# Modulation rows spread through memory instead of by TensorE, with an earlier weight queue and a reordered first slot

## The chip, the cores and the metric

One Trainium2 chip, 8 cores, one program on all of them. Each core works on one prompt sequence of 2048 rows and on 16 single-row samples. The metric is the device time of the slowest core in microseconds.

## The reference

One layer of a hybrid decoder, cut to what the change touches:

```
mod = silu(c) @ w_ada + b_ada            # 6 vectors of 1024: shift_m, scale_m, gate_m, shift_f, scale_f, gate_f
h = rmsnorm(x, g_mix) * (1.0 + scale_m) + shift_m
proj = h @ w_in                          # q, k, v, g_ret, x_lru, g_lru, 512 columns each
...                                      # rotary on q and k, retention in chunks of 128 rows, causal conv + RG-LRU
mix = concat([ret_out, lru_out]) @ w_out
x = x + gate_m * mix
h = rmsnorm(x, g_ffn) * (1.0 + scale_f) + shift_f
u = h @ w_up_conv ; gv = h @ w_up_gate
f = (gelu(causal_dwconv(u)) * gv) @ w_down
x = x + gate_f * f                       # then a final rmsnorm
```

The prompt has one c per core, so each of the six vectors is one row of 1024 numbers that multiplies or is added to every row of x. The 16 samples have a c each and use the vectors in another layout.

## The kernel before

Rows of x lie on partitions, 128 at a time: 16 tiles T of 128 rows by 1024 columns. All waits are written out by hand as semaphores. Every engine has its own program, a fixed list of operations; `F` counts the fills of each PSUM bank, so that "free5 reaches x(T)" means that ACT has emptied bank 5 after tile T.

The start. SP (queue q1 in the profile) loads c, the small vectors, the identity, x tiles 0 to 3, the first rope table `tab`, x tile 4, the mask and the samples' `xsT`. POOL (queue q0) loads weights with a cast from float32 to bf16: four pieces of `w_ada` (`pool_load_ada`, L1737), then w_in pieces 0, 1, the two small gate matrices `wr` and `wi`, and w_in 4, 5, 2, 3 (`pool_load_win`, L1741). For each w_ada piece hb TensorE runs 32 small matmuls (`pe_ada`, L564), DVE adds the bias (`modT`, L1246). The vectors then lie across partitions (feature k*128+p at partition p). What multiplies tiles must be the same row on all partitions: `pe_row` (L572) multiplies a broadcast column with the identity in float32, 4 blocks for each half of 512 columns, and ACT copies the bank to SBUF (`act_row`, L979). Rows `sh_row`, `gs_row` are made so at the start, `gate_m` in slots 2 and 3, the feed-forward shift and scale in slot 11 (into the same `sh_row`, `gs_row`), `gate_f` in feed-forward step (0, 15).

Tiles 0 to 3 are squared on ACT, scaled and shifted on DVE (L1258, L1229), transposed on TensorE (`pe_x`, L586) and copied by ACT into `hT` (L993). From tile 4 on the chain is: SP loads `xt`, ACT squares it, POOL makes rstd (L1752), DVE scales it, POOL shifts it into `h` (`pool_shift`, L1760). SP may load the next tile only when this one is shifted.

The mixer is 16 slots, one for each tile T: the two gate matmuls of the slot before (`pe_L2`, L615 and L617), q and k (`pe_qk`, L594), output and state of the tile before (L677 to L683), two matmul groups of the RG-LRU branch (`pe_L1`, L606), transposes of x tile T+4, transposes of the rotated q and k (L716), value and gate (L594), the output projection of tile T-5 (L707), the retention transposes of tile T-2 (L693), background work of the samples and the later w_ada pieces (`pe_bg`), and the scores (L666). DVE rotates q and k with the table of the tile (`dve_rope`, L1288 to L1292). Slots 0 and 1 are merged: tile 1's q/k and L1 run at the end of slot 0. There is one table buffer. Slots 11 to 14 also update the samples' retention states in four groups (L788, L795).

The feed-forward has 4 stages of 512 rows; a stage is 22 steps m of an up matmul (L842) and a gate matmul (L846), and then the down projection (L874), whose results DVE multiplies with `gate_f`. In stage 0 the weights arrive while it runs.

The lines around the change that words can't say:

```
    for T in range(4):                       # POOL, ahead of its first weight load
        e.wait_ge(xsem(S, T), 16)
    for hb in range(4):
        pool_load_ada(e, G, B, S, F, hb)
...
    if tau + 1 < NT:                         # SP, in slot tau
        e.wait_ge(S["rot"], tau + 1)
        e.dma_start(out=B["tab"][:], in_=G["c_rope"][cols(tau + 1)]).then_inc(S["d_tab"], 16)
```

Of the kernel before, what the change touches and what calls it, by code (L numbers as in the profile page):

```python
# [597 lines left out]
def pe_L1(e, B, S, F, i):  # L598
    s, c = divmod(i, 4)
    hT = B["hT%d" % (s % 2)]  # L600
    e.wait_ge(S["free5"], F.up("5", "x", 4 * s + 3))
    for j, bank in ((4, "2"), (5, "3")):
        e.wait_ge(S["d_win%d" % j], 16)
        pe_fill(e, S, F, bank, "L1", i)
        for kc in range(8):
            m = e.matmul(B["ps" + bank][:, :], B["win%d" % j][:, kc, cols(c)], hT[:, kc, :], start=kc == 0, stop=kc == 7)  # L606
        m.then_inc(S["full" + bank], 1)
# [12 lines left out]
def pe_slot(e, B, S, F, tau):  # L620
# [7 lines left out]
    if T != 1:  # L628
        pe_L1(e, B, S, F, T)
    pe_x(e, B, S, F, tau + 4)  # L630
    pe_qkT(e, B, S, F, T)
# [100 lines left out]
def pe_bg(e, B, S, F, tau):  # L732
# [3 lines left out]
    if tau == 1:  # L736
        e.wait_ge(S["cst"], 1)
        e.wait_ge(S["s_sq"], 1)
        pe_sum(e, B, S, F, "3", "ss1", B["s_sq"])
    if tau in (2, 3):  # L740
        e.wait_ge(S["free" + ada_bank(2 + tau)], ada_up(F, 2 + tau))
        pe_row(e, B, S, F, "3", ("gm", tau - 2), tau - 2, lambda k: B["modT"][:, 2, k, 16:17])
# [27 lines left out]
    if tau == 11:  # L770
        for half in range(2):
            e.wait_ge(S["free" + ada_bank(6 + half)], ada_up(F, 6 + half))
            pe_row(e, B, S, F, "5", ("fsh", half), half, lambda k: B["modT"][:, 3, k, 16:17])
        e.wait_ge(S["gsf"], 1)
        for half in range(2):
            pe_row(e, B, S, F, "5", ("fgs", half), half, lambda k: B["gsf"][:, k:k + 1])
# [116 lines left out]
def pe_ffn_bg(e, B, S, F, s, m):  # L893
    if (s, m) == (0, 15):
        for half in range(2):
            e.wait_ge(S["free5"], F.up("5", "ada", 10 + half))
            pe_row(e, B, S, F, "5", ("gf", half), half, lambda k: B["modT"][:, 5, k, 16:17])
# [1213 lines left out]
```

## Time and profile before

| | us |
|---|---|
| median of 3 runs | 964.68 (964.6 to 1066.43) |
| the profiled execution, its own time | 964.82 |
| its span, core 3 | 962.9 |
| spans of the eight cores | 951.1 to 962.9 |
| TensorE busy | 854.6 (89%) |
| VectorE (DVE) busy | 566.9 (59%) |
| ScalarE (ACT) busy | 428.2 (44%) |
| GpSimd (POOL) busy | 284.4 (30%) |

The span runs from the first to the last instruction of the slowest core. The longest of the runs, 1066.43, is one in which part of the chip was slowed and is not used. Slots begin at about 62 us, the feed-forward at about 430, the down projection of stage 0 at about 558.

### The profile page before, as it was taken

The numbers are of one execution on the slowest core, as the hardware profiler recorded it, in microseconds if no ns is written. First come the engines' busy times: TensorE is split into PE (matmuls) and PEld (weight loads), VectorE is DVE, ScalarE is ACT, GpSimd is POOL, SyncE is SP. The second block draws the span as 40 slices with busy tenths as digits, with TensorE's granted clock in tenths as the row PEclk, the third lists the DMA queues.
The fourth block names the chain that finished last, engine by engine and source line by source line (L and its number), as shares of the span: only waits on it lengthen the run. The fifth ranks groups of instructions, "written<-read, shape, count | busy, mean of one in ns | idle before, by whom it ended". The sixth has DMA issues, their size and how long they took to land.

```text
span 962.9 us, 16208 instructions; the slowest of 8 cores (951.1 to 962.9 us)
## 1 busy us (share of the span) xinstructions
PE 854.6 (89%) x5244; PEld 426.5 (44%) x5244; DVE 566.9 (59%) x1001; ACT 428.2 (44%) x719; POOL 284.4 (30%) x400
## 2 busy tenths in 40 slices
PE   0457788999888889999999889999999999999996
PEld 0433454454444444444445554444444444444442
DVE  0063698878888687675464422576426763366643
ACT  3023779778586475572233312344324433243310
POOL 3121656545457454361114022011231103300000
PEclk9997899999899998888889889999999999999999
DMA  8999864474535365699999943310152002330002
GB/s 190 173 179 184 151 163 89 94 164 138 118 107 132 73 171 153 171 172 145 198 243 179 169 101 66 88 44 1 28 132 83 25 1 67 87 103 29 1 28 83
DMA packets 51906, 108.94 MB, mean 113 GB/s; under 512 B 10336, under 2 KB 20208, under 8 KB 50544
## 3 DMA queue, kind: packets, MB, share of 16 engines
...
## 4 chain that ended last, share of the span: by engine, by line
PE 72%; DVE 11%; DMA 7%; issue 6%; POOL 2%; ACT 1%; DVEq 0%; SPq 0%; POOLq 0%; ACTq 0%
PE ps L842 16%; PE ps L846 16%; PE ps L874 14%; PE ps L594 9%; PE ps L707 6%; DMA sb_wada<-w_ada 3%; PE ps L606 2%; PE ps L788 2%; DMA sb_tab<-c_rope 1%; DVE sb_m L1288 1%; DVE sb_rot L1292 1%; DMA sb_xe<-xp 1%; PE ps L586 1%; PE ps L929 1%; PE ps L572 1%
## 5 line engine op out<-in xcount | busy, mean ns | idle before, releaser
L842 PE MATMUL ps<-sb_hT,sb_wc 128*128 128x512 bf16 x704 | 172.3, 389 | 1.2 <-DVE sb_ac L1561 1.2
L846 PE MATMUL ps<-sb_hT,sb_wg 128*128 128x512 bf16 x704 | 172.1, 389 | 0.0
L1561 DVE SCALAR_TENSOR_TENSOR sb_ac<-ps,sb_vfm,sb_ac 128x511 f32<-128x511 f32 (+1 forms) x176 | 131.8, 749 | 56.0 <-ACT sb_ac L1137 39.4
L594 PE MATMUL ps<-sb_win,sb_hT 128*128 128x512 bf16 x512 | 129.6, 411 | 9.5 <-DVE sb_m L1290 5.2
L846 PEld LDWEIGHTS ps<-sb_hT,sb_wg 128*128 128x128 bf16 x704 | 69.8, 100 | 88.0 <-issue 20.2
L842 PEld LDWEIGHTS ps<-sb_hT,sb_wc 128*128 128x128 bf16 x704 | 69.9, 100 | 87.1 <-issue 19.8
L1136 ACT ACTIVATE sb_ucar<-ps 128x2 f32<-128x2 f32 x88 | 15.2, 172 | 200.0 <-PE ps L842 199.8
L874 PE MATMUL ps<-sb_wdn_hi,sb_aT 128*128 128x512 bf16 x448 | 103.0, 382 | 0.0
L1597 DVE TENSOR_TENSOR sb_yt<-ps,sb_gate_f 128x512 f32<-128x512 f32 x32 | 21.8, 690 | 109.8 <-PE ps L874 61.9
L1760 POOL TENSOR_TENSOR sb_h<-sb_xt,sb_sh_row 128x1024 bf16<-128x1024 f32 x28 | 68.7, 2454 | 58.6 <-DVE sb_xt L1258 43.3
L594 PEld LDWEIGHTS ps<-sb_win,sb_hT 128*128 128x128 bf16 x512 | 51.6, 104 | 77.7 <-issue 38.6
L1137 ACT ACTIVATE sb_ac<-ps,sb_vfm 128x512 f32<-128x512 f32 x88 | 68.1, 773 | 0.2 <-issue 0.2
L874 PEld LDWEIGHTS ps<-sb_wdn_hi,sb_aT 128*128 128x128 bf16 x448 | 44.1, 99 | 53.5 <-issue 1.6
L606 PE MATMUL ps<-sb_hT,sb_win 128*128 128x512 bf16 x256 | 60.7, 391 | 2.4 <-DMA sb_win<-w_in 2.4
L874 PE MATMUL ps<-sb_wdn_lo,sb_aT 128*128 128x512 bf16 x256 | 61.9, 386 | 0.5 <-DVE sb_s_xn L1633 0.5
L1571 DVE TENSOR_TENSOR sb_aT<-sb_ac,ps 128x512 bf16<-128x512 f32 x88 | 59.7, 678 | 1.6 <-ACT sb_ac L1143 1.6
L1143 ACT ACTIVATE sb_ac<-sb_ac 128x512 f32<-128x512 f32 x88 | 55.3, 629 | 7.8 <-DVE sb_ac L1561 7.8
L1964 POOL TENSOR_SCALAR sb_ms<-sb_ss 128x1 f32<-128x1 f32 x16 | 3.0, 186 | 173.6 <-ACT sb_junk L1191 149.3
L993 ACT ACTIVATE sb_hT<-ps 128x1024 bf16<-128x1024 bf16 x32 | 32.9, 1029 | 46.7 <-PE ps L586 44.7
L1191 ACT ACTIVATE sb_junk<-sb_yt 128x1024 bf16<-128x1024 f32 x13 | 13.7, 1057 | 85.4 <-DMA sb_yt<-x_scr 50.9
L1750 POOL TENSOR_SCALAR sb_ms<-sb_ss 128x1 f32<-128x1 f32 x32 | 7.8, 243 | 133.3 <-ACT sb_aT L988 69.9
L564 PE MATMUL ps<-sb_scT,sb_wada 128*128 128x17 bf16 x384 | 11.7, 172 | 36.2 <-DMA sb_wada<-w_ada 34.5
...
## 6 DMA issues: line engine op xcount, KB each, us to landing
...
sb_tab<-c_rope SPq DMA_DIRECT2D x16, 512.0 KB, 7.3
sb_xt<-x_scr SPq DMA_DIRECT2D x16, 512.0 KB, 3.9
yp<-sb_yt SPq DMA_DIRECT2D x15, 512.0 KB, 4.8
sb_xt<-xp SPq DMA_DIRECT2D x12, 512.0 KB, 5.4
sb_win<-w_in POOLq DMA_DIRECT2D x6, 1024.0 KB, 48.2
sb_x1t<-xp POOLq DMA_DIRECT2D x12, 512.0 KB, 6.4
x_scr<-sb_x1t SPq DMA_DIRECT2D x12, 512.0 KB, 6.5
```

What stands on the lines that cost most here:

```text
L594: i = e.matmul(ps, hT[:, kc, cols(T % 4)], B["win%d" % j][:, kc, :], start=kc == 0, stop=kc == 7)
L606: m = e.matmul(B["ps" + bank][:, :], B["win%d" % j][:, kc, cols(c)], hT[:, kc, :], start=kc == 0, stop=kc == 7)
L707: i = e.matmul(B["ps" + bank][:, :], lhsT, B["wout"][:, kc, cols(cb, 512)], start=kc == 0, stop=kc == 7)
L842: i = e.matmul(B["ps" + bu][:, :], wc[:, c, kc, :], B["hT0"][:, kc, :], start=kc == 0, stop=kc == 7)
L846: i = e.matmul(B["ps" + bg][:, :], wg[:, c, kc, :], B["hT0"][:, kc, :], start=kc == 0, stop=kc == 7)
L874: i = e.matmul(B["ps" + bank][:, :], B["aT"][:, m, cols(t)], wdn(B, m)[:, cols(cb, 512)], start=m == order[0], stop=m == order[-1])
L993: e.activation(norm_out(B, T)[:, :, cols(T % 4)], B["ps5"][:, :].bitcast(BF16).rearrange("p (k t) -> p k t", k=8), AF.Copy).then_inc(S["fr ...
L1137: e.activation(B["ac%d" % (m % 3)][:], B["ps" + bu][:, :], AF.Identity, bias=B["vfm"][:, cfb + m:cfb + m + 1], scale=B["vfm"][:, cfw + m * ...
L1143: e.activation(B["ac%d" % ((m - 1) % 3)][:], B["ac%d" % ((m - 1) % 3)][:], AF.Gelu_apprx_tanh).then_inc(S["u_gelu"], 1)
L1561: i = e.scalar_tensor_tensor(ac[:, sh:512], B["ps" + bu][:, 0:512 - sh], B["vfm"][:, o:o + 1], ac[:, sh:512], ALU.mult, ALU.add)
L1571: e.tensor_tensor(B["aT"][:, m - 1, :], B["ac%d" % ((m - 1) % 3)][:], B["ps" + bg][:, :], ALU.mult).then_inc(S["free" + bg], 1)
L1760: e.tensor_tensor(B["h"][:], B["xt"][:], B["sh_row"][:], ALU.add).then_inc(S["hh"], 1)
```

## The change

1. The rows gate_m, feed-forward shift, feed-forward scale and gate_f are no longer made by `pe_row` and `act_row`. SP stores the 1024 numbers of `modT` (or `gsf`) to a small array in memory (`row_scr`) and loads the row from there to all 128 partitions. The stores stand in SP's slots 3, 8, 8 and 12; the loads in slot 4 (gate_m), slot 11 (the two feed-forward rows, behind the x1 store) and at the end of `sp_tail` (gate_f).
2. POOL's wait for x tiles 0 to 3 ahead of its first weight load is gone.
3. A second table buffer `tab1` (in the place of gate_m) is loaded at the start, for tile 1; the table of tile 2 is loaded in slot 1. TensorE's order in slot 0 is new.
4. Square, rstd and scaling of x tile 5 move from after the value/gate matmuls of slot 0 to before them.
5. The samples' first norm moves to the start: the square of `xsT` on ACT ahead of the copies of the first rows, the sum on TensorE (bank 7) between w_ada pieces 1 and 2, the norm on DVE ahead of slot 0. Formerly they lay in slots 1 and 2.
6. The retention transposes of tiles 0 and 1 use bank 3 instead of 6.

```diff
@@ allocate
     at(gm, "gate_m", [128, D])
     at(gm, "gate_f", [128, D])
+    at(gm, "tab1", [128, 2, 8, 64])
@@ sp_program
     e.dma_start(out=B["tab"][:], in_=G["c_rope"][cols(0)]).then_inc(S["d_tab"], 16)
+    e.dma_start(out=B["tab1"][:], in_=G["c_rope"][cols(1)]).then_inc(S["d_tab1"], 16)
@@ sp_slot
-    if tau + 1 < NT:
-        e.wait_ge(S["rot"], tau + 1)
+    if 1 <= tau < NT - 1:
+        e.wait_ge(S["rot"], tau + 1 if tau >= 2 else 1)
         e.dma_start(out=B["tab"][:], in_=G["c_rope"][cols(tau + 1)]).then_inc(S["d_tab"], 16)
     if 6 <= tau:
         sp_store_x1(e, G, B, S, tau - 6)
+    if tau == 3:
+        e.wait_ge(S["free2"], ada_up(F, 5))
+        sp_store_row(e, G, S, 0, B["modT"][:, 2, :, 16], "d_gm")
+    if tau == 4:
+        e.wait_ge(S["rot"], 2)
+        sp_load_row(e, G, S, 0, B["gate_m"], "d_gm")
+    if tau == 8:
+        e.wait_ge(S["free2"], ada_up(F, 7))
+        sp_store_row(e, G, S, 1, B["modT"][:, 3, :, 16], "d_fsh")
+        e.wait_ge(S["gsf"], 1)
+        sp_store_row(e, G, S, 2, B["gsf"][:], "d_fgs")
+    if tau == 11:
+        e.wait_ge(S["hs"], NT)
+        sp_load_row(e, G, S, 2, B["gs_row"], "d_fgs")
+        e.wait_ge(S["hh"], NT - 4)
+        sp_load_row(e, G, S, 1, B["sh_row"], "d_fsh")
+    if tau == 12:
+        e.wait_ge(S["free5"], ada_up(F, 11))
+        sp_store_row(e, G, S, 3, B["modT"][:, 5, :, 16], "d_gf")
@@ end of sp_tail, and new
+    for bank in out_banks(NT - 1):
+        e.wait_ge(S["free" + bank], F.up(bank, "O", NT - 1))
+    sp_load_row(e, G, S, 3, B["gate_f"], "d_gf")
+def sp_store_row(e, G, S, r, src, sem):
+    e.dma_start(out=G["row_scr"][r].rearrange("(k p) -> p k", p=128), in_=src, allow_slow_non_contiguous=True).then_inc(S[sem], 16)
+def sp_load_row(e, G, S, r, dst, sem):
+    e.wait_ge(S[sem], 16)
+    e.dma_start(out=dst[:], in_=G["row_scr"][r].partition_broadcast(128)).then_inc(S[sem], 16)
@@ pe_program, after the shift row of piece 1
+            if hb == 1:
+                e.wait_ge(S["cst"], 1)
+                e.wait_ge(S["s_sq"], 1)
+                pe_sum(e, B, S, F, "7", "ss1", B["s_sq"])
@@ pe_slot
     if T == 0:
+        pe_L1_half(e, B, S, F, 0, 0)
+        pe_x(e, B, S, F, 4)
         pe_qk(e, B, S, F, 1)
+        pe_L1_half(e, B, S, F, 0, 1)
+        pe_qkT(e, B, S, F, 0)
         pe_L1(e, B, S, F, 1)
@@ pe_bg, act_bg, pe_ffn_bg, act_ffn_bg: all pe_row and act_row of gm, fsh, fgs, gf removed
@@ act_program
     for T in range(4):
         act_square(e, B, S, F, T, B["he%d" % T][:])
+    e.wait_ge(S["d_xs"], 16)
+    e.activation(B["s_sq"][:], B["xsT"][:], AF.Square).then_inc(S["s_sq"], 1)
     for bank, half in (("2", 0), ("3", 1)):
         act_row(e, B, S, F, bank, "sh", half, B["sh_row"])
@@ dve_program, after the four early tiles
+    e.wait_ge(S["s_rs"], 1)
+    dve_s_norm(e, B, S, "xsT", 0, "g_mix", c).then_inc(S["s_h"], 1)
@@ dve_slot
-    dve_scale(e, B, S, F, tau + 4)
     if T != 1:
+        dve_scale(e, B, S, F, tau + 4)
         dve_rope(e, B, S, F, T)
...
     if T == 0:
         dve_rope(e, B, S, F, 1)
         dve_conv(e, B, S, F, 1, c)
+        dve_scale(e, B, S, F, 5)
@@ pool_program
-    for T in range(4):
-        e.wait_ge(xsem(S, T), 16)
     for hb in range(4):
         pool_load_ada(e, G, B, S, F, hb)
...
     for T in range(4):
         pool_rr(e, B, S, F, T, c)
+    e.wait_ge(S["free7"], F.up("7", "ss1"))
+    e.tensor_tensor(B["s_rs"][:], B["s_ms"][:], B["nhalf"][:], ALU.pow).then_inc(S["s_rs"], 1)
```

## Rows read from the trace of the kernel before

**Rows 1.** Spans and granted clock of the cores

```profile
core 3: 962.9 us, clock 0.944
```

**Rows 2.** Timeline of TensorE, start; and one row of its waits

```profile
45.51 1.01 PE L564 MATMUL ps<-sb_scT,sb_wada 128*128 128x17 bf16 x32 [3.04 <-DMA sb_wada<-w_ada]
61.55 5.23 PE L594 MATMUL ps<-sb_win,sb_hT 128*128 128x512 bf16 x16
70.88 2.87 PE L606 MATMUL ps<-sb_hT,sb_win 128*128 128x512 bf16 x8 [2.38 <-DMA sb_win<-w_in]
87.39 5.93 PE L594 MATMUL ps<-sb_win,sb_hT 128*128 128x512 bf16 x16 [5.16 <-DVE sb_m L1290]
100.35 1.01 PE L586 MATMUL ps<-sb_identb,sb_h 128*128 128x128 bf16 x8 [5.19 <-POOL sb_h L1760]
110.14 0.38 PE L615 MATMUL ps<-sb_xcb,sb_wr 128*128 128x512 bf16 x1
119.95 0.61 PE L586 MATMUL ps<-sb_identb,sb_h 128*128 128x128 bf16 x8 [1.64 <-POOL sb_h L1760]
...
PE ps L617 <- ACT sb_catr L1047: 3.5, 3, 1.6
```

**Rows 3.** Timelines of POOL, SP, ACT and DVE, start

```profile
14.59 2.35 POOL L1737 DMA_DIRECT2D sb_wada<-w_ada  x4 [13.25 <-DMA sb_xe<-xp]
...
7.17 0.69 SPq L364 DMA_DIRECT2D sb_xsT<-xsT  x1
...
49.52 0.60 ACT L979 ACTIVATE sb_gs_row<-ps 128x512 f32<-128x512 f32 x1 [6.35 <-PE ps L572]
104.60 1.04 ACT L993 ACTIVATE sb_hT<-ps 128x1024 bf16<-128x1024 bf16 x1
...
84.72 1.23 DVE L1288 TENSOR_TENSOR sb_m<-ps,sb_tab 128x1024 f32<-128x1024 f32 x1 [11.17 <-DMA sb_tab<-c_rope]
130.98 1.79 DVE L1503 TENSOR_TENSOR sb_s_hT<-sb_s_xn,sb_modT 128x128 bf16<-128x128 f32 x1
```

**Rows 4.** DMA issues, KB, us to landing; the w_in loads by tile

```profile
sb_xsT<-xsT SPq DMA_DIRECT2D x1, 64.0 KB, 10.0
sb_tab<-c_rope SPq DMA_DIRECT2D x1, 512.0 KB, 13.8
...
L1741 POOL DMA_DIRECT2D sb_win<-w_in x6: 590/626/648, 16.9 to 20.5; - x6
DMA to landing us min/median/max: 33.6/48.2/65.0
```

**Rows 5.** DMA queues by window: 3 to 15, 26 to 45, 70 to 82 us

```profile
q1 hardware_dynamic: 1028, 3.09, 91.2%
...
q0 software_dynamic: 446, 3.26, 102.0%
...
q0 software_dynamic: 227, 1.68, 81.0%
q1 hardware_dynamic: 225, 0.86, 21.2%
```

**Rows 6.** Timeline of TensorE, slots 11 and 12, feed-forward step 15

```profile
310.06 1.11 PE L572 MATMUL ps<-sb_ident,sb_modT 128*128 128x128 f32 x8
...
317.91 3.65 PE L788 MATMUL ps<-sb_s_S,sb_s_QM 128*16 128x128 f32 x32 [0.61 <-ACT sb_gs_row L979]
325.16 4.82 PE L594 MATMUL ps<-sb_win,sb_hT 128*128 128x512 bf16 x16
...
520.29 1.13 PE L572 MATMUL ps<-sb_ident,sb_modT 128*128 128x128 f32 x8 [0.84 <-ACT sb_gate_f L979]
```

**Rows 7.** The g_final row load; last up weights; a wait on core 5

```profile
DMA to landing us min/median/max: 6.2/6.2/6.2
...
sb_wg<-w_upg POOLq DMA_DIRECT2D x1, 512.0 KB, 21.6
...
PE ps L842 <- DMA sb_wg<-w_upg: 10.3, 1, 10.3
```

More of the change, by code:

```diff
@@ L348, in out_banks, with ret_bank @@
     return LAST_BANKS[n % 3], LAST_BANKS[(n + 1) % 3]
+def ret_bank(T):
+    if T < 2:
+        return "3"
+    return "0" if T == NT - 1 else "6"
 def sp_program(e, G, B, S, F):
@@ L598, in pe_L1, with pe_L1_half @@
 def pe_L1(e, B, S, F, i):
+    for half in range(2):
+        pe_L1_half(e, B, S, F, i, half)
+def pe_L1_half(e, B, S, F, i, half):
     s, c = divmod(i, 4)
     hT = B["hT%d" % (s % 2)]
+    j, bank = ((4, "2"), (5, "3"))[half]
     e.wait_ge(S["free5"], F.up("5", "x", 4 * s + 3))
[L602 to L607, printed above, removed]
+    e.wait_ge(S["d_win%d" % j], 16)
+    pe_fill(e, S, F, bank, "L1", i)
+    for kc in range(8):
+        m = e.matmul(B["ps" + bank][:, :], B["win%d" % j][:, kc, cols(c)], hT[:, kc, :], start=kc == 0, stop=kc == 7)
+    m.then_inc(S["full" + bank], 1)
 def pe_L2(e, B, S, F, i):
@@ L627, in pe_slot @@
         pe_o_kv(e, B, S, F, tau - 1)
[L628 to L631, printed above, removed]
     if T == 0:
+        pe_L1_half(e, B, S, F, 0, 0)
+        pe_x(e, B, S, F, 4)
         pe_qk(e, B, S, F, 1)
+        pe_L1_half(e, B, S, F, 0, 1)
+        pe_qkT(e, B, S, F, 0)
         pe_L1(e, B, S, F, 1)
+    else:
+        if T != 1:
+            pe_L1(e, B, S, F, T)
+        pe_x(e, B, S, F, tau + 4)
+        pe_qkT(e, B, S, F, T)
     e.wait_ge(S["free01"], F.up("01", "qk", 1 if T == 0 else T))
@@ L698, in pe_O @@
     s, t = divmod(T, 4)
-    retb = "0" if T == NT - 1 else "6"
+    retb = ret_bank(T)
     e.wait_ge(S["free" + retb], F.up(retb, "retT", T))
@@ L735, in pe_bg @@
         pe_ada(e, B, S, F, ADA_SLOT[tau])
[L736 to L742, printed above, removed]
     if 4 <= tau <= 7:
@@ L769, in pe_bg @@
         i.then_inc(S["full5"], 1)
[L770 to L776, printed above, removed]
 SKV_BANK = ["4", "5", "6", "4"]
@@ L893, in pe_ffn_bg @@
 def pe_ffn_bg(e, B, S, F, s, m):
[L894 to L897, printed above, removed]
     if (s, m) == (0, 8):
@@ L965, in act_program @@
         act_x(e, B, S, F, T)
-    e.wait_ge(S["d_xs"], 16)
-    e.activation(B["s_sq"][:], B["xsT"][:], AF.Square).then_inc(S["s_sq"], 1)
     for tau in range(NT):
@@ L1065, in act_slot @@
         act_L1(e, B, S, F, 1)
+        act_square(e, B, S, F, 5, B["h"][:])
     e.wait_ge(S["full0"], F.up("0", "vg", T))
@@ L1107, in act_bg @@
         e.activation(B["s_m"][:], B["s_m"][:], AF.Sqrt, scale=-0.25, bias=B["quarter"][:, 0:1]).then_inc(S["s_m"], 1)
-    if tau == 11:
-        e.wait_ge(S["hs"], NT)
-        e.wait_ge(S["hh"], NT - 4)
-        for half in range(2):
-            act_row(e, B, S, F, "5", "fsh", half, B["sh_row"])
-        for half in range(2):
-            act_row(e, B, S, F, "5", "fgs", half, B["gs_row"])
 def act_ffn(e, B, S, F, c):
@@ L1194, in act_ffn_bg @@
 def act_ffn_bg(e, B, S, F, s, m):
-    if (s, m) == (0, 15):
-        for bank in out_banks(NT - 1):
-            e.wait_ge(S["free" + bank], F.up(bank, "O", NT - 1))
-        for half in range(2):
-            act_row(e, B, S, F, "5", "gf", half, B["gate_f"])
     if (s, m) == (0, 12):
@@ L1254, in dve_scale @@
     if T == NT:
-        e.wait_ge(S["free5"], F.up("5", "fgs", 1))
+        e.wait_ge(S["d_fgs"], 32)
     e.wait_ge(S["rr"], T + 1)
@@ L1280, in dve_rope @@
     e.wait_ge(S["full01"], F.up("01", "qk", T))
-    e.wait_ge(S["d_tab"], 16 * (T + 1))
+    if T == 1:
+        e.wait_ge(S["d_tab1"], 16)
+    else:
+        e.wait_ge(S["d_tab"], 16 * max(T, 1))
+    tab = B["tab1"] if T == 1 else B["tab"]
     if T >= 1:
@@ L1379, in dve_ret @@
     if t >= 2:
-        e.wait_ge(S["full6"], F.up("6", "retT", t - 2))
+        e.wait_ge(S["full" + ret_bank(t - 2)], F.up(ret_bank(t - 2), "retT", t - 2))
     e.tensor_tensor(B["ret%d" % (t % 2)][:], B["gn"][:], B["sg%d" % (t % 2)][:], ALU.mult).then_inc(S["ret"], 1)
@@ L1757, in pool_shift @@
     e.wait_ge(S["hs"], T + 1)
+    if T == NT:
+        e.wait_ge(S["d_fsh"], 32)
     if T >= 5:
```

29 lines of the change are left out of this document (11 added, 18 removed).

## The prediction

> **What bounds the kernel now.** I read the spans of the cores first. The time is that of core 3, and its profiled execution took 964.82 us: a span of 962.9 us [rows 1] and 1.9 us around it, which is 0.14 us above the median of the runs, so a sum made on this trace can be set against 964.8. Then the busy rows of the page: TensorE is busy for 89% of the span, and in the 40 slices it is at 8 or 9 tenths nearly everywhere except in the first four slices, that is, before 96 us. Time must therefore be looked for in the start and in the few places where TensorE itself does work that the change takes out. So I read the chain of waits and the timeline of TensorE for the first 175 us, then everything that stands between the matmuls of slot 11 and of feed-forward step 15.
>
> The start is a chain of transfers. The first 32 small w_ada matmuls wait for the weights, the last of the four pieces is there at 45.5 us, its row is copied at 49.5, the first full matmuls run from 61.55 [rows 2, 3]. POOL issues its weights only at 14.6 us, because it waits for the four x tiles [rows 3]. From there the queue of POOL never runs dry: the six w_in pieces are issued from 16.9 to 20.5 and land 33.6 to 65.0 us later, so the first is there at 50.5 and the last (value/gate, second half) at 85.5 [rows 4]. DVE needs the second rope table, whose load waits for the first rope, takes 13.8 us and keeps DVE idle for 11.2; TensorE's value/gate matmuls therefore start at 87.4 and end at 93.3 (5.93 us for 16, at half clock) [rows 2, 3, 4]. Slot 1 then loses 5.2 us to x tile 5, slot 2 loses 1.6 to tile 6 [rows 2].
>
> **The queues.** This is the fact the start depends on. With only SP's queue at work 1028 packets went in 12 us; with only POOL's 446 (nearly all 8 KB) in 19 us, 23.5 per us. When both had work, 70 to 82 us, they moved 227 and 225: one packet of each in turn, whatever its size, 18.9 of each per us [rows 5]. A packet of SP (4 KB of a tile, or 512 bytes of a small table) pays for an 8 KB packet of POOL.
>
> **Part 1: POOL no longer waits for x.** Its queue then starts at about 1.4 us instead of 14.6, which is when SP's queue starts on x. Gain, if the lines pooled their bytes: rival A. By the equal counts the x tiles, not the weights, are slowed. What decides is xsT: the change moves its square (ACT, formerly after the x copies, with nothing behind it) ahead of the copies of the shift and scale rows, and moves the sum of it on TensorE between w_ada piece 1 and piece 2. So the four row copies and pieces 2 and 3 all stand behind the xsT load. Now it is issued at 7.2 us and lands 10.0 later, at 17.2 [rows 3, 4]. After the change it is the ninth of SP's 128-packet transfers: 4 x tiles, table 0, table 1 (new), x tile 4, mask, xsT, 1152 packets. Against them POOL has 768 packets of 8 KB (4 w_ada, 2 w_in), 256 small ones (wr, wi), then w_in again. Starting at 4.4 us: 768/18.9 = 40.6 us, some 5 us for the 256 small pairs, 128/18.9 = 6.8 us: xsT at 57 us. From there in order: square 0.3, sum 1.9, piece 2 1.0, modT and gsm 0.9, row 2.05, piece 3 1.0, 0.9, row 2.05, copy 0.6 (durations as in the same steps of pieces 2 and 3 now): the last copy ends at 67.9 where it now ends at 50.1, 17.8 us later. Piece 3 itself has been there since about 31.
>
> **Part 2: own table for tile 1, first matmuls reordered.** Everything after the copy up to the first matmuls moves with it: 61.55 + 17.8 = 79.4. By then the weights have landed (POOL's queue ends near 75, since it started 13 us earlier and shares with the same SP bytes), so the 2.4 us wait for the sixth piece [rows 2] and the 11.2 us table wait [rows 3] are gone. TensorE: q/k of tile 0 5.0 (cold, as now) to 84.4, half of the conv/gate matmuls 1.9, x4 0.8, q/k 1 3.5, other half 1.7, transposes 0.5, conv/gate of tile 1 3.5, value/gate 3.5 at full clock: end at 99.7 against 93.3 now, 6.4 later. The sample's norm (four small DVE operations, about 1.2 us) goes ahead of the scaling of tile 4; tile 4 is needed at 86 and ready at 83, so it is hidden; with that cover gone it costs 1.2.
>
> **Part 3: slot 1.** The square, rstd and scaling of tile 5 are done before the slot, the 5.2 us wait goes [rows 2]. What is late next is ACT: from the end of value/gate (93.3) to the end of the copy of tile 5 (105.6) it is busy without pause [rows 3]; of these 12.3 us the square (1.1) and a 1.0 us wait for TensorE leave, about 10.3 remain. Bank 5 is free again then, so the gate matmuls of slot 1, now at 110.1 [rows 2], come at 99.7 + 10.4 = 110.1: the 6.4 us are paid back, the fp32 sum (1.8) and half-clock matmuls inside this window are cover. SP no longer loads a table in slot 0; that of tile 2 is issued behind x tile 6, at about 103, and has the 15 us to rope 2. Slot 2: x tile 6 is asked for 3 us later relative to this chain than now, between 0 and 2.5 us lost; DVE loses the norm, which runs from 129.97 to 132.7, its last operation stretched to 1.79 [rows 3], a gain of 2.7. DVE and POOL set slots 2 to 4 (their operations follow each other without gaps there), so the two gate_m row products, and the two 1.6 us waits of TensorE for the catr copy in bank 6 [rows 2] that bank 3 removes, gain nothing: taken at 0, at most 5. I take the loss of tile 6 at 2.2, near its upper end, since its load then shares the lines with more. Start in all: 0 + 2.7 - 2.2 = 0.5 us gained.
>
> **Part 4: slot 11.** The four fp32 row products and the waits for their copies run on TensorE from 310.06 to 317.91 with the scores between them (0.4, and 0.6 wait) [rows 6]; DVE stands idle for 7.0 us meanwhile. Without them the scores start at 310.1 and the sample group at 311.0, when its 1 MB state lands (issued 301.8, 9.2 us): 6.9 us. Right behind, the clock is at half for 3.4 us and q/k takes 4.8 instead of 3.6 [rows 6]; without the sparse stretch in front I count 1.2 gained, bounds 0 and 1.2. The loads of both rows are issued on SP behind the x1 store, at about 307 to 311 in today's time, 2.1 us each to issue; the only broadcast row now landed in 6.2 us [rows 7], the table of that slot in 9.6. They are there at 316 to 321; the scaling of tile 16 asks at 320, its shift at 324. Cost 0, at most 1.
>
> **Part 5: feed-forward step 15.** Two row products with a 0.84 wait [rows 6], 2.85 us in all. Against it stand 128 more packets (gate_f) on a transfer system that is full from 412 to 555 us: an SP packet's own time is 21.2% of 16 engines' 12 us over 225 packets, 0.18 us [rows 5], so 128 of them on 16 engines are 1.4 us. The weights of step 20 land 21.6 us after 510.8, at 532.4 [rows 7], and are used at 535.3: 2.9 us of slack against 2.85 + 1.4. So core 3 gains 1.4, between 0 and 2.9. On core 5 step 16 already waits 10.3 us for its weights [rows 7], so there nothing is gained; it ends 6 us earlier than core 3 and does not set the time.
>
> **Part 6: the stores of the rows.** 1024 elements of 4 bytes each, at slots 3, 8, 12; no row shows such a store. Below 0 is excluded, as nothing is taken away there. Behind them on SP stand the next x loads, a slot of 17 us later, and gate_m has two slots. Taken at 0, rival C else. The Trainium skill (DMA: Bandwidth & Descriptors, Rules for kernel authors) says that a strided last dimension becomes one descriptor per element; no row of this trace settles that for these stores.
>
> **Sum.** 0.5 + 6.9 + 1.2 + 1.4 = 10.0; 964.8 - 10.0 = 954.8, forecast **955 us**. Own range: xsT between 50 and 66 us gives +7 and -9, so 946 to 965.
>
> **Rivals.** **A, the bytes are pooled**, or x keeps its lead: then xsT is there before piece 3, which lands about 4 us earlier than now (13 us of earlier start, minus 9 to 10 us of SP bytes at the 380 GB/s of 10 to 14 us). Value/gate then ends at 82 instead of 93.3, slot 1 gives another 6.4, slot 2 2.6 less: with the norm about 18, plus 9.5: 937 us. For it: SP's queue was 91% busy at only 258 GB/s [rows 5], so there is room. Against: the counts 227 and 225. The Trainium skill prices a DMA by itself (same page, Anatomy of one DMA): 2.0 us plus the bytes at 436 GB/s. By that all of SP's 3.6 MB take about 10 us and this rival holds; the 13.8 us of the 512 KB table [rows 4], which the formula puts at 3.2, speak against it. **B, slower than before: SP gets less than one in two.** The lone table's 13.8 us [rows 4], less 2 us of latency, are 1.48 us for each of 8 packets per engine, 10.8 packets per us. Then POOL's queue empties first, near 70, SP has 450 packets left, xsT at 75: 18 us more than in the forecast, 973. It decides from xsT later than 67. For it: that row. Against: the window in which both had a backlog. **C, a row arrives late**: if the 4-byte packets alternate with 8 KB ones, 1024/18.9 = 54 us, against 35 us of cover for gate_m: up to 19 us, 974. Against: in slot 3 POOL's pieces have small packets. **D, the rows are not what the slot waits for**: in slot 11 the scaling waits for d_fgs instead; 4 us fewer, 959, inside the forecast's range.
>
> **Chances.** Forecast with D 0.62, A 0.18, B 0.15, C 0.05. About 2% is also what a measurement of this kernel can tell from no change. Under 945.4: A and 0.01 of the forecast, 0.19. Over 984: the ends of B and C together, 0.04. Between: 0.77. The range takes A's and B's centres in: 936 to 973.
>
> **What would show it.** xsT's square on ACT near 57 us and TensorE's piece 2 right behind it, though its weights landed long before; w_in never waited for; no wait for the table; value/gate ending near 100; the gate matmuls of slot 1 near 110; no L572 in slot 11 and DVE's 7 us gone; a wait for weights at step 20 of about 1 us, at step 16 of core 5 of over 13. Wrong it would be if the square comes before 45 us, or if core 3's mean clock of 0.944 [rows 1] (0.81 in the windows from 355 to 514 us, on cores 2 and 3 alone) were no longer below the 0.962 of the others: core 5, the slowest of those, ends 6 us earlier, so up to 4 us less.

## The result and the profile after

| | us |
|---|---|
| before, median of 4 runs | 964.77 (964.6 to 1066.43) |
| after, median of 4 runs | 1004.59 (1003.65 to 1006.79) |
| ratio, 95% interval | 1.0404 (1.0362 to 1.0446) |
| profiled execution after, span of core 5 | 1005.2, 1003.3 |

The changed kernel is 40 us slower; 955 (936 to 973) had been forecast. Core 5 is the slowest now, so I compare it with core 5 of before (956.6 us, clock 0.962): 46.7 us. Core 3 of before had ended 6 us later than that, at a clock of 0.944 [rows 1]; after the change all cores lie within 0.954 to 0.958. In some executions, of the kernel before too, part of the chip was granted less clock; the medians and ratios below leave out those that this lengthened most, and where it shows in the rest (the first four runs below, down to 0.905) I compare the cores with the highest clock.

```profile
core 5: 1003.3 us, clock 0.954
```

To see where a kernel falls behind, take an operation that occurs once in every slot and subtract its times. ACT's copy of the values (L1067 before, L1106 after) is one. From its timeline on core 5, for tiles 4, 5, 8 and 9, before and then after:

```profile
160.90 0.62 ACT L1067 ACTIVATE sb_v_bf<-ps 128x512 bf16<-128x512 f32 x1
179.03 0.62 ACT L1067 ACTIVATE sb_v_bf<-ps 128x512 bf16<-128x512 f32 x1
238.59 0.61 ACT L1067 ACTIVATE sb_v_bf<-ps 128x512 bf16<-128x512 f32 x1
265.32 0.62 ACT L1067 ACTIVATE sb_v_bf<-ps 128x512 bf16<-128x512 f32 x1
```

```profile
179.66 0.64 ACT L1106 ACTIVATE sb_v_bf<-ps 128x512 bf16<-128x512 f32 x1
208.85 0.62 ACT L1106 ACTIVATE sb_v_bf<-ps 128x512 bf16<-128x512 f32 x1
268.63 0.62 ACT L1106 ACTIVATE sb_v_bf<-ps 128x512 bf16<-128x512 f32 x1
307.10 0.62 ACT L1106 ACTIVATE sb_v_bf<-ps 128x512 bf16<-128x512 f32 x1
```

The same difference for the tiles, in us later than before. Here and in the experiments it is always taken against core 5 of before; the eight cores of before differ by up to 4.1 us among themselves at tile 2.

| tile | 0 | 1 | 2 | 3 | 4 | 5 | 8 | 9 | 11 | 12 | 13 | 15 | end |
|---|---|---|---|---|---|---|---|---|---|---|---|---|---|
| core 5 | 24.5 | 21.6 | 18.3 | 17.8 | 18.8 | 29.8 | 30.0 | 41.8 | 41.8 | 35.1 | 44.8 | 42.8 | 46.7 |

So there are six events: the start costs 17.8; three jumps of 11.0, 11.8 and 9.7 come with the stores in slots 3, 8 and 12; slot 11 gives 6.7; the feed-forward loses 3.9. On the eight cores the jumps are 7 to 12 us after slot 3, 2 to 12 after slot 8, 8 to 12 after slot 12 (to tile 14).

**The start.** TensorE, ACT and SP of core 5, against [rows 2, 3]:

```profile
72.72 3.56 PE L780 MATMUL ps<-sb_s_sq,sb_ones 128*128 128x16 f32 x16 [46.82 <-ACT sb_s_sq L998]
95.93 5.10 PE L640 MATMUL ps<-sb_win,sb_hT 128*128 128x512 bf16 x16
113.05 3.62 PE L640 MATMUL ps<-sb_win,sb_hT 128*128 128x512 bf16 x16
127.02 0.38 PE L666 MATMUL ps<-sb_xcb,sb_wr 128*128 128x512 bf16 x1 [0.53 <-ACT sb_hT L1031]
```

```profile
72.27 0.31 ACT L998 ACTIVATE sb_s_sq<-sb_xsT 128x128 f32<-128x128 f32 x1 [25.26 <-DMA sb_xsT<-xsT]
83.90 0.60 ACT L1017 ACTIVATE sb_gs_row<-ps 128x512 f32<-128x512 f32 x1 [3.15 <-PE ps L618]
```

```profile
7.53 6.80 SPq L374 DMA_DIRECT2D sb_xsT<-xsT  x1
...
sb_xsT<-xsT SPq DMA_DIRECT2D x1, 64.0 KB, 64.7
```

TensorE stands for 46.8 us before the sum of the sample norm, which waits for one 64 KB load (64.7 us from issue to landing, the last number of its row), and w_ada pieces 2 and 3 are behind it. The queues in the window from 4 to 72 us:

```profile
DMA packets 2966, 12.88 MB, mean 189 GB/s; under 512 B 362, under 2 KB 1003, under 8 KB 1899
...
q0 software_dynamic: 1483, 9.00, 80.0%
q1 hardware_dynamic: 1483, 3.88, 19.6%
```

The window held exactly as many packets of each queue, 21.8 per us.

**Behind the stores.** SP and ACT of core 5 around slot 4, then the queues in the windows 159 to 162, 162 to 168 and 171 to 174 us:

```profile
156.35 1.55 SPq L477 DMA_DIRECT2D row_scr<-sb_modT  x1
171.90 0.34 SPq L403 DMA_DIRECT2D sb_xt<-xp  x1
172.99 6.94 SPq L424 DMA_DIRECT2D sb_tab<-c_rope  x1
```

```profile
190.55 1.06 ACT L1026 ACTIVATE sb_h<-sb_xt 128x1024 bf16<-128x1024 f32 x1 [9.77 <-DMA sb_xt<-xp]
```

```profile
q1 hardware_dynamic: 1197, 0.57, 76.1%
...
q1 hardware_dynamic: 6, 0.00, 0.1%
...
q0 software_dynamic: 44, 0.09, 113.6%
```

The window of before that answers to the last one, 172 to 175 us, is this:

```profile
q0 software_dynamic: 243, 0.49, 108.0%
```

The 1024 small packets are recorded in about 3 us. For 6 us after them next to nothing moves, though POOL issued a w_ada piece at 166; then its 2 KB packets take 1.24 us each (113.6% of 16 engines' 3 us over 44) instead of 0.21. The x tile asked for at 171.9 is used at 190.6. I call this stretch the shadow of the store. In slot 8 it is instructions that don't come: TensorE waits 9.9 us in the middle of a group for nothing but its own issue, and one packet of an instruction queue, begun in the window 275 to 280 us, takes 14.1% of 16 engines' 5 us, 11.3 us. In slot 12 it is the sample state. SP in slot 8, the instruction queue in that window, TensorE, and its wait for feed-forward weights:

```profile
263.75 0.38 SPq L477 DMA_DIRECT2D row_scr<-sb_modT  x1
264.22 0.64 SPq L477 DMA_DIRECT2D row_scr<-sb_gsf  x1
```

```profile
q8 instruction: 1, 0.02, 14.1%
```

```profile
287.96 0.41 PE L804 MATMUL ps<-sb_s_hT,sb_win 128*128 128x16 bf16 x9 [9.89 <-issue]
...
352.03 3.65 PE L830 MATMUL ps<-sb_s_S,sb_s_QM 128*16 128x128 f32 x32 [0.58 <-DMA sb_s_S<-st_ret]
386.13 5.06 PE L830 MATMUL ps<-sb_s_S,sb_s_QM 128*16 128x128 f32 x32 [8.49 <-DMA sb_s_S<-st_ret]
```

```profile
PE ps L884 <- DMA sb_wg<-w_upg: 17.8, 1, 17.8
```

The row at 352.03 is slot 11: no row products stand ahead of the sample group there. The last one is TensorE's wait for the weights of step 16 (10.3 on this core before, [rows 7]).

The slot-12 jump of core 5 begins ahead of its own store. SP asks for the sample state 13 us before it issues that store, and the state is slow by then: 17.3 us to landing instead of 9.0 for the same load before the change. SP's two issues, and its queue in the window 371 to 375 us, which ends 6 us ahead of the store:

```profile
368.46 0.73 SPq L491 DMA_DIRECT2D sb_s_S<-st_ret  x1
381.23 1.19 SPq L477 DMA_DIRECT2D row_scr<-sb_modT  x1
...
q1 hardware_dynamic: 56, 0.20, 52.2%
```

That is 0.60 us for each packet (52.2% of 16 engines' 4 us over 56); before, with 77.1% over 346 packets from 341 to 345 us, it was 0.14. On five of the other cores the same store was issued at 363 to 367 us of their own spans. So the shadow seems to reach from one core to another; experiment 5 has a second case.

### The profile page after: what moved, and what is told of

Read it like the earlier page. It is cut to its first block, busy times and chain, and to the rows that moved or that the text cites. A ratio compares the mean times of both kernels' runs of the same rounds, so it can differ in the third digit from the quotient of the medians.

```text
span 1003.3 us, 16078 instructions; the slowest of 8 cores (991.2 to 1003.3 us)
## 1 busy us (share of the span) xinstructions
PE 827.3 (82%) x5180; PEld 412.6 (41%) x5180; DVE 563.4 (56%) x1001; ACT 422.5 (42%) x711; POOL 282.8 (28%) x400
## 4 chain that ended last, share of the span: by engine, by line
PE 61%; DMA 14%; DVE 9%; issue 8%; POOL 3%; another core or an unknown queue 3%; ACT 2%; SPq 1%; DVEq 0%; POOLq 0%; ACTq 0%
PE ps L916 14%; PE ps L884 13%; PE ps L888 13%; PE ps L640 7%; PE ps L763 4%; DMA sb_xe<-xp 4%; DMA sb_xr<-xp 3%; DMA sb_s_S<-st_ret 3%; PE ps L657 2%; DMA sb_xt<-xp 2%; PE ps L830 2%; DMA sb_wg<-w_upg 1%; POOL sb_h L1791 1%; DMA x_scr<-sb_xr 1%
## 5 line engine op out<-in xcount | busy, mean ns | idle before, releaser
L884 PE MATMUL ps<-sb_hT,sb_wc 128*128 128x512 bf16 x704 | 167.8, 382 | 17.8 <-DMA sb_wg<-w_upg 17.8
L888 PE MATMUL ps<-sb_hT,sb_wg 128*128 128x512 bf16 x704 | 166.3, 379 | 0.2
L1166 ACT ACTIVATE sb_ucar<-ps 128x2 f32<-128x2 f32 x88 | 15.2, 173 | 209.5 <-PE ps L884 209.5
L657 PE MATMUL ps<-sb_hT,sb_win 128*128 128x512 bf16 x256 | 58.1, 379 | 0.0
L1031 ACT ACTIVATE sb_hT<-ps 128x1024 bf16<-128x1024 bf16 x32 | 32.9, 1029 | 44.8 <-PE ps L632 42.7
L1288 DVE SCALAR_TENSOR_TENSOR sb_xt<-sb_xt,sb_rstd,sb_gs_row 128x1024 f32<-128x1024 f32 x28 | 44.0, 1571 | 12.4 <-POOL sb_rstd L1781 12.3
```

What stands on the lines that cost most here:

```text
L884: i = e.matmul(B["ps" + bu][:, :], wc[:, c, kc, :], B["hT0"][:, kc, :], start=kc == 0, stop=kc == 7)
L888: i = e.matmul(B["ps" + bg][:, :], wg[:, c, kc, :], B["hT0"][:, kc, :], start=kc == 0, stop=kc == 7)
L1288: e.scalar_tensor_tensor(x[:], x[:], B["rstd"][:, T % 4:T % 4 + 1], B["gs_row"][:], ALU.mult, ALU.mult).then_inc(S["hs"], 1)
```

## Experiments

**1. What the rows cost and give: rows by TensorE again, start as changed.**

```diff
-        sp_store_row / sp_load_row (slots 3, 4, 8, 11, 12, end of sp_tail)
+        pe_row + act_row in slots 2, 3, 11 and step (0, 15), as before the change
```

> The changed kernel, with all four rows made by TensorE and copied by ACT again and no row stored or loaded; the start as changed. Theory S (the 4-byte stores hold up the other transfers and so the slot they fall in): q/k of tile 2 stays some 17 us later than before the change, but the three jumps behind it (about 12 us in slot 4, 12 in slot 8, 10 in slots 12 and 13) vanish and the 6.9 us of row products in slot 11 come back: 1004.6 - 34 + 7 = 978 us (973 to 983). Rival T (the jumps come from the late start, which shifts loads against each other): they stay, 1004.6 + 7 = 1011, in any case over 995.

Measured: 1008.29 us, ratio 1.0391 (1.0322 to 1.0459), with cores 2 to 5 at clock 0.915 to 0.921 and at 998.0 to 1002.5 us. Core 0 at 0.973 took 973.5. On cores 0, 1, 6 and 7 (0.944 and up) the start is 16 to 19 us late, and the tiles behind slots 3, 8 and 12 step by 1.2 to 2.9, 0.1 to 1.3 and 0.1 to 0.9 us; in the changed kernel most of these steps are 8 to 12. Theory S holds for the jumps. The total is in rival T's range, but not through jumps: cores 2 to 5 lose some 3.7 us in each of the slots 6 to 8, where their granted clock is 0.81 against 1.00 on the other four (190 to 260 us).

**2. What the start costs: POOL's wait back, rows through memory.**

```diff
+    for T in range(4):
+        e.wait_ge(xsem(S, T), 16)
     for hb in range(4):
         pool_load_ada(e, G, B, S, F, hb)
```

> The changed kernel, with POOL's wait for x tiles 0 to 3 put back ahead of its first weight load; rows through memory as changed. Theory X (without the wait SP's transfers get through at half pace and the load of xsT, now ahead of the row copies, lands last): xsT is there at about 25 us, the last row copy at about 51, the start is level with the kernel before or up to 6 us ahead of it, the stores' 34 us less slot 11's 7 stay: 980 to 988 us. Rival Y (the new order in slot 0 and the moved norm cost the 17 us themselves): 1000 us or more.

Measured: ratio 1.0022 (0.9976 to 1.0068) against the kernel before. xsT's square and the first matmuls of core 3 (958.5 us, clock 0.956):

```profile
19.57 0.31 ACT L998 ACTIVATE sb_s_sq<-sb_xsT 128x128 f32<-128x128 f32 x1 [5.10 <-DMA sb_xsT<-xsT]
60.83 5.93 PE L640 MATMUL ps<-sb_win,sb_hT 128*128 128x512 bf16 x16
```

All cores are 9.2 to 10.7 us ahead of before at tile 2, where the changed kernel is 17.4 to 20.5 behind. Theory X holds, and the gain is larger than its 0 to 6 us; the new order in slot 0 by itself is a gain. The stores then take it back (at tile 9 core 7 is 0.8 us ahead, core 2, clock 0.955, is 12 behind), by less than I had put: the median, 970.9, is below my 980 to 988.

**3. The wait alone taken from the kernel before.**

```diff
-    for T in range(4):
-        e.wait_ge(xsem(S, T), 16)
```

> The kernel before, with only POOL's wait for x tiles 0 to 3 taken away. Theory X: the row copies don't wait for xsT here, the four w_ada pieces come earlier (the last by about 31 us instead of 45.5), the x tiles later (the fourth at about 45 us instead of 14); the transposes of tile 3 then set the first matmuls, at 58 to 63 us against 61.6: 955 to 968 us. Rival Y (starving the x tiles is by itself what costs): first matmuls at 70 us or later, 972 us or more.

Measured: ratio 1.0044 (1.0013 to 1.0075). Core 4, clock 0.961:

```profile
45.81 1.06 ACT L988 ACTIVATE sb_he<-sb_xe 128x1024 bf16<-128x1024 f32 x1 [6.58 <-DMA sb_xe<-xp]
65.52 6.14 PE L594 MATMUL ps<-sb_win,sb_hT 128*128 128x512 bf16 x16
```

The fourth x tile comes at 45.8, 30 us later than with the wait, and ACT, which squares it ahead of the row copies, holds those back: the first matmuls start at 64.3 to 65.8 on the eight cores, at 58.2 to 61.8 before. Neither theory's bound was quite met (58 to 63; over 70), but the sign is the same on every core: the wait was worth having even before xsT was moved.

**4. xsT loaded ahead of the x tiles, without the wait** (rows by TensorE).

```diff
+    e.dma_start(out=B["xsT"][:], in_=G["xsT"]).then_inc(S["d_xs"], 16)
     for T in range(4):
         e.dma_start(out=xbuf(B, T)[:], ...
```

> The changed kernel with the rows by TensorE as in a_rowspe, and the load of xsT issued ahead of the x tiles; POOL still doesn't wait. Theory X (xsT is what the late start hangs on): its square follows that of tile 3 at about 46 us, the last row copy ends at about 57 us instead of 84, the first matmuls start near 69 instead of 96, and by slot 2 the kernel is level with the one before within 5 us: 960 to 970 us. Rival Y (the x tiles and tables themselves come too late): first matmuls at 80 us or later, 972 us or more.

Measured: ratio 1.0204 (1.0132 to 1.0275), cores 0 and 1 at clock 0.908. Core 2 (968.0 us, 0.943):

```profile
53.74 0.29 ACT L980 ACTIVATE sb_s_sq<-sb_xsT 128x128 f32<-128x128 f32 x1
77.37 5.74 PE L608 MATMUL ps<-sb_win,sb_hT 128*128 128x512 bf16 x16
```

The square stands behind that of x tile 3, which is at 52.7 now, 7 us later than I had put it; the first matmuls are at 77, some 19 us earlier than in the changed kernel, and tile 2 is 0.7 us behind before instead of 18.3. The total (median 990.5) is in rival Y's range through cores 0 and 1; cores 2 to 5, at 0.941 to 0.945, took 966 to 969. xsT's place in the queue is what the 17 us hung on; where my numbers were off, I had taken the time of x tile 3 from the changed kernel and not counted xsT's own packets ahead of it.

**5. What in a store is slow.** Stores of numbers nobody reads (one is a load), added to the kernel before, four to a kernel; what differs is the slot and the access pattern.

```diff
+    if tau == 5:
+        e.dma_start(out=G["dm"][1][0:8, :].rearrange("k p -> p k"), in_=B["modT"][:, 2, :, 16], ...)
```

> The kernel before with a store added on SP at the end of its slots 3, 5, 7 and 9, of numbers nobody reads. Slot 3: 1024 packets of 4 bytes, each into a place of its own 512 bytes from the next. Slot 5: the same 1024 numbers as the change stores them, 16 partitions into each 64 bytes. Slot 7: 1024 packets of 4 bytes, the 8 numbers of a partition next to each other. Slot 9: 128 packets of 32 bytes. Theory N (each packet that writes less than a full block of memory is slow, wherever it goes): slots 4, 6 and 8 lose 8 to 14 us each, slot 10 loses 0 to 2. Rival C (it is several packets writing into the same 64 bytes): slot 4 loses nothing, slot 6 loses 8 to 14. Rival D (the layout of the change is harmless by itself, the slots of the change were hit by something else): none loses.

> The kernel before with transfers added on SP at the end of its slots 3, 5, 7 and 9, of numbers nobody uses. Slot 3: a store of 1024 packets of 64 bytes. Slot 5: a load of 1024 packets of 4 bytes. Slot 7: a store of 512 packets of 4 bytes, laid out as in the change. Slot 9: a store of 1024 such packets. Theory N (the small write is slow, not the number of packets): slots 4 and 6 lose 0 to 3 us, slot 8 loses about half of what slot 10 loses, and slot 10 loses 8 to 14 us. Rival P (every packet costs, whatever it carries): slots 4 and 6 lose as much as slot 10.

> The kernel before with a store of 4-byte packets added on SP at the end of its slots 3, 5, 7 and 9, of numbers nobody reads. Slot 3: 1024 packets 64 bytes apart, one to each 64 bytes. Slot 5: 1024, 16 bytes apart, four to each 64. Slot 7: 1024, 32 bytes apart, two to each 64. Slot 9: 128 packets next to each other, sixteen to each 64. Theory C (packets that write into the same 64 bytes take turns, about 1.1 us each, whatever the number of packets): landing after 5 to 6 us in slot 3, 8 to 10 in slot 5, 6 to 7 in slot 7, 18 to 21 in slot 9. Rival R (what counts is that all go to one small region of memory): 5 to 20 by the size of the region, so slot 3 (64 KB) less than slot 7 (32 KB) less than slot 5 (16 KB), and slot 9 with an eighth of the packets 7 at most.

> The kernel before with small stores added on SP at the end of its slots 3, 5, 7 and 9, of numbers nobody reads. Slot 3: 1024 packets of 4 bytes, 8 bytes apart. Slot 5: 1024 of 16 bytes without gaps. Slot 7: 1024 of 8 bytes without gaps. Slot 9: 32 of 4 bytes without gaps. Theory U (what takes turns are packets within one unit of about 16 bytes; 16 bytes apart was harmless): landing after over 10 us in slots 3, 7 and 9, 6 to 8 in slot 5. Rival V (it is packets that touch each other without a gap): 7 us in slot 3, over 10 in slots 5, 7 and 9. Rival W (it is how many of them share 64 bytes, from eight on): over 10 us in slots 3, 7 and 9, 7 in slot 5.

Landings of single stores, issues of one kernel to a fence (b_doses slots 3, 5, 7; b_doses2 slots 3, 7; b_doses3 slots 5, 9; b_doses4 slots 3, 5); the last number is us from issue to landing:

```profile
dm<-sb_modT SPq DMA_DIRECT2D x1, 4.0 KB, 5.3
dm<-sb_modT SPq DMA_DIRECT2D x1, 4.0 KB, 20.4
dm<-sb_modT SPq DMA_DIRECT2D x1, 4.0 KB, 18.0
```

```profile
dm<-sb_modT SPq DMA_DIRECT2D x1, 64.0 KB, 5.0
dm<-sb_modT SPq DMA_DIRECT2D x1, 2.0 KB, 20.5
```

```profile
dm<-sb_modT SPq DMA_DIRECT2D x1, 4.0 KB, 7.3
dm<-sb_modT SPq DMA_DIRECT2D x1, 0.5 KB, 13.2
```

```profile
dm<-sb_modT SPq DMA_DIRECT2D x1, 4.0 KB, 8.2
dm<-sb_modT SPq DMA_DIRECT2D x1, 16.0 KB, 6.5
```

Each row was measured in one execution, the landings on 1 to 8 of its cores. The last column is what tiles lose around that slot, whichever core's store did it:

| packets | places | landing, us | slots behind it lose, us |
|---|---|---|---|
| 1024 x 4 B | 512 B apart | 5.1 to 6.1 | 0 |
| 1024 x 64 B | 512 B apart | 5.0 | 0 |
| 1024 x 4 B | 64 B apart | 6.0 to 7.0 | 0 |
| 1024 x 4 B | 32 B apart | 7.1 to 7.5 | 0 |
| 1024 x 4 B | 16 B apart | 7.0 to 7.3 | 0 |
| 1024 x 4 B | 8 B apart | 7.1 to 10.7 | 0 |
| 1024 x 4 B | no gap, as in the change | 19.4 to 24.2 | 0 to 5.5 in slot 6, 3.6 to 9.8 in slots 10, 11 |
| 1024 x 4 B | no gap, 8 of a partition together | 18.0 to 21.3 | 0.4 to 7.5 |
| 512 x 4 B | no gap, as in the change | 20.5 | 0 to 2.1 |
| 128 x 4 B | no gap | 12.4 to 13.2 | 0 to 8.4 |
| 32 x 4 B | no gap | 8.5 to 12.5 | 0 to 1 |
| 1024 x 8 B | no gap | 8.0 to 11.5 | 0 |
| 1024 x 16 B | no gap | 6.5 to 8.0 | 0 |
| 128 x 32 B | no gap | 5.4 to 6.0 | 0 to 0.8 |
| load, 1024 x 4 B | no gap | - | 0 |

Neither the number of packets (theory P) nor that they are small (theory N) by itself makes a store slow: 1024 of 4 bytes, 64 or more bytes apart, land in 7 us and cost nobody anything. It is slow when many packets write next to each other: up to four into the same 64 bytes cost 1 or 2 us, eight a few, sixteen some 13 to 15 with 512 packets or more, less with 128 or 32. That is rival C's direction and rival W's threshold, but not theory C's 1.1 us for each turn; and against the region (rival R) stand the 128 packets in 512 bytes, which land after the 1024 in 16 KB. In b_doses4 each of the three landings that W put above 10 us was below it on half of the cores or more. What in the memory or the engines does this is open. Open too is why the loss of the slots differs so between cores. One reason shows in b_doses. Its core 4 issues the store of slot 7 here:

```profile
232.34 0.62 SPq L427 DMA_DIRECT2D dm<-sb_modT  x1
```

Yet its transfers are slow well ahead of it. Windows 213 to 216 and 225 to 228 us, each 3 us long:

```profile
q0 software_dynamic: 265, 0.54, 110.2%
...
q1 hardware_dynamic: 11, 0.05, 60.7%
```

In the second there are 20 packets of POOL's queue and these 11 of SP's, which take 2.6 us each. This core loses 5.8 us from tile 7 to tile 8. Four of the other cores had issued the store at 214 to 217 us of their own spans. No stretch like it is in the kernel before or in a_wait_rowsT. So what a slot loses may be due to another core's store. In both cases the next core is among those that had issued theirs (core 5 here, at 215; core 4 in the changed kernel, at 365), but which cores reach which wasn't tested, and the cores' times have no common start in the traces.

**6. Rows transposed first, and the wait back.** One transpose on TensorE and one small copy on ACT lay a row out on 8 partitions, and the store has 8 packets of 512 bytes:

```diff
-    e.dma_start(out=G["row_scr"][r].rearrange("(k p) -> p k", p=128), in_=src, allow_slow_non_contiguous=True)
+    e.dma_start(out=G["row_scr"][r].rearrange("(k p) -> k p", p=128), in_=src)      # src [8, 128]
+        i = e.transpose(B["ps" + bank][0:8, cols(n)], src, B["ident"][:])           # slots 3, 7, 11
```

> The changed kernel with POOL's wait for x back, and each row laid out by a transpose on TensorE into 8 partitions, copied by ACT, stored in 8 packets of 512 bytes, then loaded to all partitions as in the change. Theory S (it is the 4-byte packets that hold up the transfers): no jump behind slots 3, 8 and 12, value/gate of tile 4 and of tile 9 both some 11 us earlier than in the kernel before, slot 11 another 7 us: 16 to 20 us less than the kernel before on a core with the same clock, 945 to 950 us. Rival L (the 512 KB loads of the rows or the traffic through memory as such cost): a jump of 5 us or more in slots 4, 11 or the first feed-forward stage, 955 us or more.

> The changed kernel with POOL's wait for x back and all rows by TensorE and ACT: what is left of the change is the start (second table, order of slot 0, moved norm, bank 3). Theory: the 11 us gained up to slot 2 stay to the end: 10 to 12 us less than the kernel before on a core with the same clock, 953 to 956 us. Rival (a later wait, for x tiles or feed-forward weights, takes them back): 962 us or more.

> The kernel before, its start untouched, with only the rows changed: laid out on 8 partitions by a transpose on TensorE, stored in 8 packets of 512 bytes, loaded to all partitions in the slots of the change. Theory: slot 11 gives 6 to 7 us (9.5 less 3.1 in a_wait_rowsT), slots 2 and 3 give 0 to 3, and the wait for feed-forward weights in stage 0 grows from 10.3 to 15 to 17 us and takes most of it back: 1 to 4 us less than the kernel before on a core with the same clock, 961 to 965 us. Rival (the weights come earlier too): 955 to 958 us.

Measured: a_wait_rowsT 957.60 us, ratio 0.9884 (0.9834 to 0.9933); a_wait_rowspe 0.9989 (0.9960 to 1.0018); b_rowsT 0.9977 (0.9950 to 1.0003). 957.6 is 8 us above the 945 to 950 that I expected. a_wait_rowspe, median 965.8, is 10 above its 953 to 956, and there the rival holds. No jumps in either kernel with transposed rows: theory S again. But rival L holds in the feed-forward, where the wait for weights is longer by over 5 us (experiment 7). Tile 2 to tile 11 of b_rowsT (core 5) lose 2.2 us, slot 11 gives 6.6, tile 15 is 6.1 ahead, and the end 1.8 (954.8 us against 956.6). The start alone (a_wait_rowspe, core 3) is 7.3 ahead at tile 2 and 1.6 at tile 4: the gate_m products of TensorE and the catr copy of tile 1 now follow each other in bank 3 (TensorE waits 6.9 us for catr in slots 2 and 3). With the rows elsewhere less of that is lost: a_wait_rowsT, core 5, 7.9 ahead at tile 2, 6.0 at tile 4, 11.7 at tile 15, and again only 6.0 at the end. So both gains exist and on this core about half is given back in the feed-forward.

**7. Who gives it back.** TensorE's wait for the weights of step 16, core 5 of b_rowsT, a_wait_rowsT and a_wait_rowsT_gf:

```profile
PE ps L882 <- DMA sb_wg<-w_upg: 18.3, 1, 18.3
```

```profile
PE ps L901 <- DMA sb_wg<-w_upg: 20.2, 1, 20.2
```

```profile
PE ps L902 <- DMA sb_wg<-w_upg: 13.6, 1, 13.6
```

The last one loads gate_f behind step 19 instead of at the end of `sp_tail`, where it went out some 14 us ahead of these weights:

```diff
+    e.wait_ge(S["full" + g_bank(0, 19)], F.up(g_bank(0, 19), "g", 0, 19))
+    sp_load_row(e, G, S, 3, B["gate_f"], "d_gf")
```

> As a_wait_rowsT, with the load of gate_f moved from the end of the mixer behind the gate matmuls of feed-forward step 19. Theory G (the row's 128 packets stand against the weights of step 16 and cost 3 to 5 us there, and its part of the gain is given back so): the wait for step 16's weights falls from 18 to 20 us to 14 to 16, and the kernel takes 3 to 4 us less than a_wait_rowsT's 957.6: 953 to 955 us. Rival (the wait grew because everything ahead of it got faster than the loads, not through gate_f): the wait stays at 18 to 20, 957 to 958 us.

> As a_wait_rowsT, but POOL waits only for x tiles 0 and 1, and so issues its weights at about 11.5 us instead of 14.7. Theory X (x tiles, tables and xsT must be through before the weights compete): the later x tiles and tables slow down, xsT moves from 20 to 28 us or later but stays ahead of w_ada piece 2 at 36; pieces come 2 to 3 us earlier, the first matmuls at 59 to 62 us instead of 62.7: equal to a_wait_rowsT or up to 3 us less. Rival (any overlap starves SP as in the changed kernel): xsT past 45 us, first matmuls past 66.

> As a_wait_rowsT_gf, with POOL waiting for x tiles 0 and 1 only. Theory G: 3 to 4 us less than a_wait2_rowsT's 956.8; with the 3 us that the earlier weights gave up to slot 15, if they last, 950 to 954 us. Rival: as a_wait_rowsT_gf or above.

Measured: a_wait_rowsT_gf 949.0 us, 0.9871 (0.9838 to 0.9905). a_wait2_rowsT took 956.7 and 956.9 us in two executions, too few for a ratio; its xsT came at 38.8 us on core 5, later than theory X had it, and TensorE waited 4.7 us for it, yet the cores were 10.8 and 8.4 us ahead at tile 2 (cores 0 and 5). **a_wait2_rowsT_gf: 945.7 us, 0.9827 (0.9803 to 0.9851), 1.7% faster than the kernel before and the best version found.** Theory G holds for the wait: it fell by 6.6 us on core 5, and on the eight cores from 18.2 to 21.8 down to 11.6 to 14.7. The ratios of the two kernels, 0.9884 and 0.9871, were taken on different chips and don't tell them apart.

## Why the prediction was wrong

**The queues, one packet each in turn: right.** 1483 and 1483 packets in 68 us. Rival A (pooled bytes) is out: 9.00 MB of one against 3.88 MB of the other. The price of a DMA by itself that it leaned on stands in the Trainium skill (DMA: Bandwidth & Descriptors, Anatomy of one DMA) for transfers that POOL issues; SP's 64 KB of xsT took 64.7 us beside a full queue.

**Part 1, xsT: the mechanism right, the count too small.** I put its landing at 57 us and it was used at 72.3. The mean rate came out right, partly by luck: my 1152 packets in 52.6 us are 21.9 per us, and 21.8 were seen, but with 160 and 161 packets of 4 bytes in the two queues' counts. For 1483 of SP's went before the square, 331 more than I had, and 331/21.8 is the 15.2 us that were missing. 128 of them are the identity, which I had not counted: without POOL's wait it lands after 11.8 us instead of 3.1. The rest are small: of the 2966 packets 362 are under 512 bytes, 160 of POOL's and 161 of SP's with 4 bytes, and 41 of SP's next load, which began before the last packet of xsT. The Trainium skill (DMA: Bandwidth & Descriptors, Why a DMA increments its semaphore by 16 and not by 1) says that each engine ends its share with a write to the semaphore. By it, as an estimate, a 128-packet transfer on 16 engines is 144 packets, and ten of them are 1440; the trace agrees, with 1280 of data and 161 of 4 bytes. The step that failed is the list "4 x tiles, table 0, table 1 (new), x tile 4, mask, xsT, 1152 packets". The sum then took 3.56 us instead of 1.9. Together 16.9 us. Two slips in the arithmetic are small: the steps behind xsT add up to 10.7 us, not 10.9, and 7 and 9 us around 955 give 948 to 964, not 946 to 965.

**Parts 2 and 3: right in their working.** From the last row copy to the end of value/gate I had 31.8 us, and it was 32.1 (84.5 to 116.6); from there to slot 1's gates 10.4, and it was 10.4 (to 127.02). The table and weight waits are gone. The 6.4 us were paid back as forecast, but the delay was 23.3, and 16.9 stayed: cover of fixed size hides a fixed size. Slot 2 changed this by under 1 us. Rival B's time for xsT, 75 us, was near, but its mechanism (SP gets less than one in two) was wrong.

**Part 4, slot 11: 6.9 us forecast, 6.7 seen.** The 1.2 us of clock behind it don't show.

**Part 5: the size was off.** I put gate_f's 128 packets at 1.4 us of a full system, and gave core 5 no gain and no loss. They cost much more: moving that load away took 6.6 us off the wait for the weights (experiment 7). Core 5 loses 3.9 where it was to lose nothing, and it sets the time.

**Part 6, the stores at 0: this step cost most, 32.5 us on core 5.** I bounded them by who waits for the row (rival C), and no row was late. The price was the shadow on other transfers, which seems to reach other cores: an x tile, TensorE's instructions, a sample state. With rows by TensorE (experiment 1) or in packets of 512 bytes (experiment 6) the jumps are gone. "No row shows such a store" should have made the upper bound wide rather than the value 0. The Trainium skill (DMA: Bandwidth & Descriptors, Specifications) says that below 512 bytes a transfer engine reads, modifies and writes; I had weighed only its rule on the number of descriptors. The runs show that size alone does not decide: 4-byte packets that don't share 64 bytes landed in 5.1 to 7.0 us, nearly as quick as 64-byte ones (5.0), and those without gaps in 18.0 to 24.2.

Sum on core 5: +16.9 and 0.9 in the start, +32.5 for the three jumps, -6.7 for slot 11, +3.9 in the feed-forward, -0.8 between, 46.7. Against core 3 of before, which ended 6 us later, it is 40.
